# Decoder block with 32 experts: last gate-up weights ahead of the last down weights, row-group scatter, final norm's gain ahead of its root

## Chip, cores and metric

One core of one Trainium2 chip runs the whole program. The metric is device time of one execution in microseconds (us), lower is better.

## What is computed

One decoder block on 256 tokens of width 1024, all in float32: an adaLN-conditioned token mixer (gated convolution and differential attention), then a mixture of 32 experts with 4 taken per token, then a final RMSNorm. The change touches the second half:

```python
def rmsnorm(x, g):
    r = xf * lax.rsqrt(jnp.mean(xf * xf, axis=-1, keepdims=True) + EPS)
    return r * g
...
    logits = hf @ w_router + b_router; top 4 of 32, softmax over the 4
    gu = xb @ w_gate_up[e] + b_gate_up[e]          # 1024 x 2048 weights
    glu = minimum(gu[:, ::2], 7); lin = clip(gu[:, 1::2], -7, 7)
    act = glu * sigmoid(1.702 * glu) * (lin + 1)
    y = act @ w_down[e] + b_down[e]                # 1024 x 1024 weights
    out[token] += y * weight
...
    x = x + gate2 * moe(h)
return rmsnorm(x, normf_g)
```

## The kernel before, in words

The program is written for the five engines by hand; each engine's program is one list, and semaphores order them. The front (to about 285 us) computes modulation, projections, attention, the residual and the routing, with weights streamed from HBM. Then comes a loop over pairs of experts, 16 pairs, i = 2m + p being the expert.

**Buffers.** Expert weights come in slots of 2 MB (128 partitions x 4096 floats). Gate-up of an expert is four slots, down is two. There are ten slots: four for gate-up of even experts (0 to 3), two for down (4, 5, shared by all experts), four for gate-up of odd experts (6 to 9). In the order lists below `expert_86` holds slots 0 and 1, `expert_87` 2 and 3, `expert_88` 4 and 5, `expert_89` and `expert_90` 6 to 9.

**SyncE** (lines 452 to 628) issues all expert loads into one queue. `rest_of_next(i, parity)` waits until the two down slots of expert i are used (`down_used`) and loads down of i + 1 into them; `first_of_second` and `blocks_of_second` wait for `up_used` of expert i and load gate-up of i + 2. At the end the order is: down 29, gate-up 30, down 30, gate-up 31, down 31, each slot one transfer, and then four stores of the result.

**TensorE** (`pair`, lines 1067 to 1127). Per expert: `up`: the 1024 x 2048 product of up to 64 gathered tokens, 32 matmuls of 128 rows x 64 columns, moving 512, which the trace shows as 64 records (float32 takes two each) (L1087); in odd experts, after two of its eight steps, the transposes of the routing weights `wp` of the pair (L1079), which VectorE copies into `st`; in even experts `scatter(m)` (L1061): four matmuls with `st` (128 rows: 64 of each expert of the previous pair) and `y2` add the finished rows into the sum held in PSUM banks 4 to 7; `gather` (L1032) picks the tokens of the next expert; `gate_up_bias` (L1013) starts its sum, four matmuls of 32 rows; transposes of the activation (L1112) into bank 3; transposes of the gathered tokens (L1040); the down product into bank 3 (L1125), 16 matmuls.

**VectorE** (`pair`, L1766 on) clips and multiplies the activation (L1776 to L1785), scales the gathered tokens into `xg` (`tokens_in`, L1712, L1714), makes the next one-hot tables (L1700, L1756), and multiplies the down product by the gate `g2b` into `y2` (L1796, two instructions of 64x512). **ScalarE** does the sigmoid, reads the gathered tokens (L1312) and the transposed activation into `aT` (L1329).

**The end.** After the last down product: two L1796, four scatter matmuls with 64 rows (L1136) one after the other in the order `LAST_PARTS`, on ScalarE four squares with a row sum, one per bank (L1338), on GpSimd per token tile an addition of two halves, a scaling and a power (L644, L638, L640), on VectorE four products of sum, root and final gain (L1814), each followed by a 256 KB store (L627).

## Time and profile before

| what | value |
|---|---|
| median of 3 runs | 1202.04 us (1201.13 to 1202.29) |
| profiled execution | 1202.73 us, its span 1200.9 us |
| TensorE busy | 1148.3 us, 96% |
| VectorE, ScalarE busy | 427.1 us (36%), 208.7 us (17%) |
| moved by the transfers | 470.55 MB, mean 392 GB/s |
| granted TensorE clock, mean | 0.99 |

The profile is one execution; its times are microseconds from the span's start. The share of busy time says how full an engine was, the DMA share how full the 16 DMA engines were, and neither says by itself what a change is worth: for that one reads which wait ends last in the stretch concerned.

### The profile page before, as it was taken

Reading aid. Unit: us, or ns where it says so; the run is one execution under the profiler, and the core shown is the slowest. Engines: PE = TensorE matmul, PEld = TensorE weight load, DVE = VectorE, ACT = ScalarE, POOL = GpSimd, SP = SyncE. Lnnn points to the kernel's source line nnn. Section 1 sums busy time; section 2 is a strip of 40 time slices with the busy share of each in tenths; the row PEclk is TensorE's granted clock in tenths of the full one; section 3 lists DMA queues with packets and bytes.
Section 4 is the critical chain, followed back from the end, with each engine's and each line's share of the span. In section 5 each row is a group of like instructions: output and inputs, shape, how many; then the busy total and the mean of one; then the engine's idle time right before and its main releaser. Section 6 shows DMA issues by size and latency. Waiting matters only on the chain.

```text
span 1200.9 us, 14877 instructions
## 1 busy us (share of the span) xinstructions
PE 1148.3 (96%) x5981; PEld 534.5 (45%) x5981; DVE 427.1 (36%) x806; ACT 208.7 (17%) x333; POOL 21.0 (2%) x40
## 2 busy tenths in 40 slices
PE   7999999999999999999999999999999999999997
PEld 4787899984333333333333333323333333333332
DVE  4667776663233222222222222222322223222222
ACT  4346644341011010101010101010110101010001
POOL 1000010000000000000000000000000000000000
PEclk9999999999999999999999999989999999999999
DMA  9999456699999999999999999999999999999994
GB/s 337 394 359 338 167 194 240 254 387 382 393 436 427 430 434 427 431 433 427 432 433 427 432 433 427 426 429 430 428 414 434 428 430 434 428 430 433 423 428 204
DMA packets 52547, 470.55 MB, mean 392 GB/s; under 512 B 4399, under 2 KB 9980, under 8 KB 31526
## 3 DMA queue, kind: packets, MB, share of 16 engines
q1 hardware_dynamic: 50308, 467.99, 93.7%
q10 hardware_dynamic: 2210, 2.16, 0.6%
q8 instruction: 20, 0.33, 0.1%
q14 instruction: 9, 0.07, 0.0%
HBM read 469.08 MB, written 1.06 MB: 392 GB/s over the span
## 4 chain that ended last, share of the span: by engine, by line
PE 71%; DMA 22%; DVE 3%; ACT 2%; issue 1%; SPq 0%; ACTq 0%; DVEq 0%; POOLq 0%; POOL 0%
PE ps L1087 24%; PE ps L1125 16%; PE ps L855 14%; DMA expert<-in_w_gate_up 12%; DMA expert<-in_w_down 10%; PE ps L1061 5%; PE ps L1032 2%; PE ps L799 2%; PE ps L1013 1%; PE ps L1112 1%; ACT r_work L1329 1%; PE ps L712 1%; DVE r_v L1785 1%; PE ps L763 0%; DVE r_v L1782 0%
## 5 line engine op out<-in xcount | busy, mean ns | idle before, releaser
L1087 PE MATMUL ps<-expert,r_work 128*64 128x512 f32 x2048 | 449.8, 593 | 8.6 <-DMA expert<-in_w_gate_up 7.8
L1087 PEld LDWEIGHTS ps<-expert,r_work 128*64 128x64 f32 x2048 | 146.3, 137 | 295.2 <-issue 278.9
L1125 PE MATMUL ps<-expert,r_work 128*64 128x512 f32 x1024 | 237.4, 616 | 19.2 <-DMA expert<-in_w_down 10.8
L1776 DVE TENSOR_SCALAR r_v<-ps 128x512 f32<-128x512 f32 x32 | 22.1, 692 | 366.5 <-PE ps L1087 366.5
L1125 PEld LDWEIGHTS ps<-expert,r_work 128*64 128x64 f32 x1024 | 74.2, 141 | 160.4 <-issue 141.4
L1325 ACT ACTIVATE r_v<-r_v 128x512 f32<-128x512 f32 x32 | 20.2, 630 | 707.8 <-DVE r_v L1776 707.8
L1796 DVE TENSOR_TENSOR r_work<-ps,r_gb 64x512 f32<-64x512 f32 x64 | 44.0, 688 | 168.5 <-PE ps L1125 168.0
L1450 DVE TENSOR_TENSOR w_lo<-stage,w_hi 128x2048 fp32r<-128x2048 f32 x36 | 82.3, 2290 | 40.0 <-ACT w_hi L1183 40.0
L855 PE MATMUL ps<-x_hi,w_hi 128*128 128x256 f32 x304 | 87.3, 287 | 1.1 <-issue 1.0
L855 PE MATMUL ps<-x_lo,w_hi 128*128 128x256 f32 x304 | 86.0, 283 | 0.0
L855 PE MATMUL ps<-x_hi,w_lo 128*128 128x256 f32 x304 | 86.0, 283 | 0.0
L1183 ACT ACTIVATE w_hi<-stage 128x2048 fp32r<-128x2048 f32 x36 | 68.9, 1913 | 95.2 <-PE ps L855 63.4
L855 PEld LDWEIGHTS ps<-x_hi,w_hi 128*128 128x128 f32 x304 | 58.2, 192 | 7.5 <-issue 7.5
L1032 PE MATMUL ps<-x_sb,r_work 128*64 128x512 f32 x256 | 61.2, 599 | 0.0
L1712 DVE TENSOR_TENSOR r_work<-ps,small 128x256 f32<-128x256 f32 x64 | 27.0, 421 | 92.6 <-PE ps L1040 92.6
L1061 PE MATMUL ps<-r_work 128*128 128x512 f32 x128 | 59.2, 605 | 0.0
L855 PEld LDWEIGHTS ps<-x_lo,w_hi 128*128 128x128 f32 x304 | 58.3, 192 | 0.0
L855 PEld LDWEIGHTS ps<-x_hi,w_lo 128*128 128x128 f32 x304 | 58.3, 192 | 0.0
L1061 PEld LDWEIGHTS ps<-r_work 128*128 128x128 f32 x128 | 23.0, 189 | 35.9 <-issue 35.9
L1013 PE MATMUL ps<-r_cu,r_work 32*64 32x512 f32 x256 | 34.8, 613 | 0.0
L1032 PEld LDWEIGHTS ps<-x_sb,r_work 128*64 128x64 f32 x256 | 16.9, 136 | 39.7 <-issue 39.0
L1785 DVE TENSOR_TENSOR r_v<-r_v 128x512 f32<-128x512 f32 x32 | 33.5, 1047 | 1.1
(228 smaller groups left out, 878.5 us busy)
## 6 DMA issues: line engine op xcount, KB each, us to landing
expert<-in_w_gate_up SPq DMA_DIRECT2D x44, 4096.0 KB
expert<-in_w_down SPq DMA_DIRECT2D x64, 2048.0 KB, 18.5
expert<-in_w_gate_up SPq DMA_DIRECT2D x40, 2048.0 KB, 29.5
stage<-in_w_in SPq DMA_DIRECT2D x24, 1024.0 KB, 7.2
stage<-in_w_ada SPq DMA_DIRECT2D x16, 1024.0 KB, 8.9
ada_first<-in_w_ada SPq DMA_DIRECT2D x16, 256.0 KB, 6.6
ada_first<-in_w_ada SPq DMA_DIRECT2D x8, 512.0 KB, 11.6
stage<-in_w_o_attn SPq DMA_DIRECT2D x4, 1024.0 KB, 8.1
```

The source lines that it names most:

```text
L799: m = pe.matmul(ps[:, bank, side * S:side * S + S], w_slice, x_slice, start=(n == 0 and step == 0 and side == 0 and k == 0), stop=(n == 3 ...
L855: m = pe.matmul(out_ap, lhs, rhs, start=first, stop=last, skip_group_check=True)
L1013: pe.matmul(ps[CAP * g:CAP * g + CAP, j, :], sel[rows_of], bgu[rows_of, :], start=True, stop=False)
L1032: mm = pe.matmul(ps[CAP * half:CAP * half + CAP, 2, :], g_hot[:, t, :], x_sb[:, t, 512 * half:512 * half + 512], start=(t == 0), stop=(t = ...
L1061: pe.matmul(ps[:, 4 + 2 * t + half, :], st[:, t * P:t * P + P], y2[:, 512 * half:512 * half + 512], start=False, stop=False, skip_group_ch ...
L1087: mm = pe.matmul(ps[CAP * g:CAP * g + CAP, j, :], xg[:, 2 * (k % 4) + k // 4, :], buf[:, col:col + 512], start=False, stop=(k == KD - 1))
L1125: mm = pe.matmul(ps[CAP * half:CAP * half + CAP, 3, :], aT[:, ch, CAP * g:CAP * g + CAP], expert[n][:, col:col + 512], start=(q == 0), sto ...
L1183: act.activation(w_hi[n % 2], src, ACT.Copy).then_inc(hi_ready, 1)
L1450: v.tensor_tensor(w_lo[n % 2], src, w_hi[n % 2], ALU.subtract).then_inc(lo_ready, 1)
L1712: own.done(v.tensor_tensor(dst[:, qs], src[:, qs], per_chunk(a2, qs), ALU.mult))
L1785: v.tensor_tensor(act_sb.rearrange("p (c n) -> p n c", c=4), lin.rearrange("p (n c) -> p n c", c=4), sig.rearrange("p (n c) -> p n c", c=4 ...
L1796: ins = v.tensor_tensor(y2[CAP * p:CAP * p + CAP, 512 * half:512 * half + 512], ps[rows_in, 3, :], g2b[rows_in, 512 * half:512 * half + 51 ...
```

## The change

1. **Order of the last loads.** SyncE issues down 29, gate-up 30, gate-up 31, then down 30 in three pieces (2 MB, 1 MB, 1 MB) into slots 4 and 5, and down 31 in five pieces (three of 1 MB, two of 512 KB) into slots 0 and 1, which gate-up 30 has left. TensorE's last pair is written out: product 30, scatter, gather and transposes, product 31, half of down 30, transposes of activation 31 (into bank 2), the other half, a quarter of down 31 (into bank 0), scatter of expert 30, the rest of down 31, scatter of expert 31.
2. **Scatter by row group.** `y2` is now 128x512: rows 0 to 63 hold the first 512 columns of an expert's rows, rows 64 to 127 the others. `wp` holds the same 64 columns twice, so that its transpose `st` has them in both row groups. There is a scatter for every expert, four matmuls of 64 rows, alternating between the row groups, and the transposes of `wp` and the copy to `st` (two buffers) happen for every expert. The gate `g2h`, b_down and its scaling are laid out the same way. L1796's two instructions become one of 128x512.
3. **Final norm.** ScalarE squares 128x1024 at once, one per token tile. VectorE multiplies the sum by the final gain while GpSimd makes the root (two steps, no addition). Then ScalarE scales tile 0 by the root, VectorE tile 1, each in two halves with a store behind each.

```diff
-LAST_PARTS = [(0, 0), (1, 0), (0, 1), (1, 1)]
+LAST_PIECES = [((0, 4), (4, 6), (6, 8)), ((0, 2), (2, 4), (4, 6), (6, 7), (7, 8))]
...
-        y2 = r_work[:, 512:1536]
-        st = r_work[:, 1536:1792]
+        y2 = r_work[:, 512:1024]
+        st = [r_work[:, 1536:1792], r_work[:, 1152:1408]]
+        aT_last = r_work[:, 0:512].rearrange("p (c n) -> p c n", c=4)
...
+            def last_down(p):
+                for n, (first, end) in enumerate(LAST_PIECES[p]):
+                    j = first // 4
+                    if p == 0:
+                        sp.wait_ge(down_used, 4 * ahead_of_final + 2 + j + 1)
+                    else:
+                        sp.wait_ge(up_used, 2 * UP_SLOTS * final + j + 1)
+                    cols = slice(D * (first - 4 * j), D * (end - 4 * j))
...
+                    sp.dma_start(dst[:, cols], src).then_inc(piece_landed[p][n], 16)
+
+            rest_of_next(2 * ahead_of_final, 0)
             for p in range(2):
-                rest_of_next(2 * ahead_of_final + p, p)
                 first_of_second(2 * ahead_of_final + p, p, True)
-            rest_of_next(2 * final, 0)
-            for n in range(2 * T):
-                t, cols = n // 2, slice(512 * (n % 2), 512 * (n % 2) + 512)
-                sp.wait_ge(y_out, n + 1)
-                sp.dma_start(out_dram[t, :, cols], x_sb[:, t, cols]).then_inc(stored, 16)
+            for p in range(2):
+                last_down(p)
...
             for t in range(T):
-                pool.wait_ge(fin_sumsq, 2 * t + 2)
-                root_of_halves(t).then_inc(r_fin_ready, 1)
+                pool.wait_ge(fin_sumsq, t + 1)
+                root(stat[:, 2 + t:3 + t], stat[:, 4 + t:5 + t], D, t).then_inc(r_fin_made, 1)
...
-            def scatter(m):
-                pe.wait_ge(st_ready, m + 1)
-                pe.wait_ge(y_ready, 2 * m + 1)
+            def scatter(weights, end):
                 for t in range(T):
                     for half in range(2):
-                        pe.matmul(ps[:, 4 + 2 * t + half, :], st[:, t * P:t * P + P],
-                                  y2[:, 512 * half:512 * half + 512], start=False, stop=False,
-                                  skip_group_check=True)
+                        rows_of = slice(CAP * half, CAP * half + CAP)
+                        mm = pe.matmul(ps[:, 4 + 2 * t + half, :], weights[rows_of, t * P:t * P + P], y2[rows_of, :],
+                                       start=False, stop=end, skip_group_check=True)
...
+            def pair(m):
                 for p in range(2):
                     i = 2 * m + p
+                    up_product(i, p, m, False)
+                    pe.wait_ge(st_ready, i + 1)
                     pe.wait_ge(y_ready, i + 1)
+                    scatter(st[1 - p], False)
+                    next_tokens(i + 1)
+                    turn_act(i, 3)
+                    turn_gathered(i + 1)
...
             with pe.Fori(0, final) as m:
-                pair(m, False)
-            pair(final, True)
...
+                pair(m)
+            up_product(2 * final, 0, final, True)
+            pe.wait_ge(st_ready, 2 * final + 1)
+            pe.wait_ge(y_ready, 2 * final + 1)
+            scatter(st[1], False)
+            next_tokens(2 * final + 1)
+            turn_act(2 * final, 3)
+            turn_gathered(2 * final + 1)
+            up_product(2 * final + 1, 1, final, True)
+            pe.wait_ge(aT_ready, 2 * final + 1)
+            last_down_pieces(0, 0, 1)
+            pe.wait_ge(st_ready, 2 * final + 3)
+            turn_act(2 * final + 1, 2)
+            last_down_pieces(0, 1, len(LAST_PIECES[0]))
+            pe.wait_ge(aT_ready, 2 * final + 2)
+            last_down_pieces(1, 0, 1)
+            pe.wait_ge(y_ready, 2 * final + 2)
+            scatter(st[0], False)
+            last_down_pieces(1, 1, len(LAST_PIECES[1]))
+            pe.wait_ge(last_rows, 1)
+            scatter(st[1], True)
...
+            for t in range(T):
+                act.wait_ge(last_scatter, 2 * t + 2)
+                if t:
+                    act.wait_ge(fin_sumsq, t)
+                act.activation(r_cu[:, 0:D], ps[:, 4 + 2 * t:6 + 2 * t, :].rearrange("p b n -> p (b n)"), ACT.Square,
+                               accum_out=stat[:, 4 + t:5 + t]).then_inc(fin_sumsq, 1)
+            act.wait_ge(fin_gain, 1)
+            act.wait_ge(r_fin_made, 1)
+            for half in range(2):
+                cols = slice(512 * half, 512 * half + 512)
+                act.activation(x_sb[:, 0, cols], x_sb[:, 0, cols], ACT.Copy, scale=stat[:, 2:3]).then_inc(y0_out, 1)
...
-                    if p == 0:
-                        v.wait_ge(st_ready, m + 1)
+                v.wait_ge(wp_turned, i + 1)
                 for t in range(T):
-                    ins = v.tensor_scalar(wp[:, t, CAP * p:CAP * p + CAP], iota, posm[:, t, bass.ds(e, 1)],
+                    ins = v.tensor_scalar(wp[:, t, :].rearrange("p (h n) -> p h n", h=2),
+                                          iota.unsqueeze(1).broadcast_to([P, 2, CAP]), posm[:, t, bass.ds(e, 1)],
                                           comb[:, t, bass.ds(e, 1)], ALU.is_equal, ALU.mult)
...
+            def final_gain(t):
+                v.wait_ge(fin_sumsq, t + 1)
+                v.tensor_tensor(x_sb[:, t, :], ps[:, 4 + 2 * t:6 + 2 * t, :].rearrange("p b n -> p (b n)"), nfb,
+                                ALU.mult).then_inc(fin_gain, 1)
+
             v.wait_ge(nf_landed, 16)
...
+            final_gain(0)
+            final_gain(1)
+            v.wait_ge(fin_gain, 2)
+            v.wait_ge(r_fin_made, 2)
+            for half in range(2):
+                cols = slice(512 * half, 512 * half + 512)
+                v.tensor_scalar(x_sb[:, 1, cols], x_sb[:, 1, cols], stat[:, 3:4], None, ALU.mult).then_inc(y1_out, 1)
```

**TensorE, the last expert before:** from product 31 (slots in `expert_89`, `expert_90`) to the end of its program.

```order
L1087 MATMUL ps<-expert_89,r_work 64x512 x8
L1074 REGISTER_ALU
L1079 MATMUL ps<-cst,r_work 128x128 x2
L1087 MATMUL ps<-expert_89,r_work 64x512 x8
L1087 MATMUL ps<-expert_90,r_work 64x512 x16
L1095 REGISTER_ALU
L1098 MATMUL ps<-r_work 128x512 x4
L1112 MATMUL ps<-cst,r_v 128x128 x4
L396 ISA
L1125 MATMUL ps<-expert_88,r_work 64x512 x16
L1136 MATMUL ps<-r_work 128x512 x4
```

Behind product 31 stand a scatter, the transposes and a whole down product. Down 30 had its place ahead of product 31.

**TensorE, the same stretch in the changed kernel:** from the last half of product 31.

```order
L1104 MATMUL ps<-expert_90,r_work 64x512 x16
L1114 MATMUL ps<-expert_88,r_work 64x512 x8
L1123 MATMUL ps<-cst,r_v 128x128 x4
L1114 MATMUL ps<-expert_88,r_work 64x512 x8
L1114 MATMUL ps<-expert_86,r_work 64x512 x4
L1080 MATMUL ps<-r_work 128x512 x4
L1114 MATMUL ps<-expert_86,r_work 64x512 x12
L1080 MATMUL ps<-r_work 128x512 x4
```

Down 30 (`expert_88`) has moved behind product 31, and down 31 reads `expert_86`. Transposes and a scatter stand between the pieces.

**SyncE, the last loads of the changed kernel:** from the last gate-up slots of expert 31 (`expert_90`) to the stores. L626 and L628 are waits, the first for `down_used`, the second for `up_used`.

```order
L468 DMA expert_90<-in_w_gate_up 128x4096
L626 ISA
L633 ISA
L633 DMA expert_88<-in_w_down 128x4096
...
L633 DMA expert_88<-in_w_down 128x2048
...
L633 DMA expert_88<-in_w_down 128x2048
L628 ISA
L633 ISA
L633 DMA expert_86<-in_w_down 128x2048
```

Before, two loads `expert_88<-in_w_down 128x4096` stood ahead of the four of `expert_89` and `expert_90`, and two more behind them.

## Rows read from the trace of the kernel before

**Rows 1.** The page: the chain that ended last, by engine.

```profile
PE 71%; DMA 22%; DVE 3%; ACT 2%; issue 1%; SPq 0%; ACTq 0%; DVEq 0%; POOLq 0%; POOL 0%
```

**Rows 2.** Busy time by stretch: engines with instructions, clock, DMA share, GB/s.

```profile
320.00:400.00 80.00, 78.22 (x372) 27.52 (x370) 22.14 (x49) 8.04 (x11) 0.00 (x0) 1.00 1.01 432
...
990.00:1105.00 115.00, 106.24 (x494) 36.18 (x492) 29.73 (x66) 9.86 (x14) 0.00 (x0) 1.00 1.00 430
```

**Rows 3.** Timeline of SyncE's queue: start, duration of the row, issues.

```profile
311.56 3.76 SPq L467 DMA_DIRECT2D expert<-in_w_down  x2
...
475.64 3.75 SPq L467 DMA_DIRECT2D expert<-in_w_down  x2
...
530.29 3.91 SPq L467 DMA_DIRECT2D expert<-in_w_down  x2
```

**Rows 4.** The chain that ended last, first expert: start, us, what.

```profile
284.53 0.48 PE ps L1040 x4
...
286.06 13.95 PE ps L1087 x64
300.01 3.63 PE ps L1061 x8
303.64 1.87 PE ps L1032 x8
305.51 1.02 PE ps L1013 x8
306.52 0.60 PE ps L1112 x4
...
318.40 0.37 PE ps L1079 x2
```

**Rows 5.** The same chain, from the end of down 29 on.

```profile
1134.26 0.02 issue
...
1136.82 38.00 DMA expert<-in_w_gate_up
1174.82 0.04 issue
1174.86 3.65 PE ps L1087 x16
...
1183.49 7.11 PE ps L1125 x32
...
1191.36 3.71 PE ps L1136 x8
...
1196.99 0.75 DVE x_sb L1814
```

**Rows 6.** Busy time by stretch, around the down product of expert 0.

```profile
311.00:312.00 1.00, 1.00 (x8) 0.37 (x6) 0.00 (x0) 0.00 (x0) 0.00 (x0) 1.00 0.07 16
```

**Rows 7.** Who waited for whom in the loop: us in total, times, longest.

```profile
PE ps L1112 <- DVE r_v L1785: 6.9, 15, 0.5
```

**Rows 8.** Busy time by stretch, in the tail.

```profile
1182.00:1183.00 1.00, 0.73 (x5) 0.42 (x4) 0.00 (x0) 0.23 (x1) 0.00 (x0) 1.00 0.58 246
...
1199.00:1200.00 1.00, 0.00 (x0) 0.00 (x0) 0.00 (x0) 0.00 (x0) 0.00 (x0) 0.50 1.00 373
```

**Rows 9.** Timeline, the last quarter of product 30: start, us; idle before it.

```profile
1144.81 3.65 PE L1087 MATMUL ps<-expert,r_work 128*64 128x512 f32 x16 [0.27 <-DMA expert<-in_w_gate_up]
```

**Rows 10.** Busy time by stretch, in the front.

```profile
0.00:100.00 100.00, 91.08 (x632) 69.94 (x633) 60.02 (x84) 44.12 (x65) 6.72 (x10) 1.00 1.00 368
```

**Rows 11.** Instructions of 1024 columns: busy us, mean ns, idle before.

```profile
L1154 ACT ACTIVATE r_xn<-x_sb 128x1024 f32<-128x1024 f32 x2 | 2.1, 1048 | 1.4 <-DMA x_sb<-in_x 1.4
L1348 DVE TENSOR_SCALAR r_xn<-x_sb,small 128x1024 f32<-128x1024 f32 x2 | 1.4, 747 | 0.0
L1509 DVE COPY r_gb<-ps 128x1024 f32<-128x1024 f32 x2 | 2.4, 1219 | 0.0
```

**Rows 12.** Timeline, first square and last root.

```profile
1192.52 0.60 ACT L1338 ACTIVATE r_cu<-ps 128x512 f32<-128x512 f32 x1 [9.16 <-PE ps L1136]
...
1196.14 0.19 POOL L638 TENSOR_SCALAR small<-small 128x1 f32<-128x1 f32 x1
```

211 lines of the change are left out of this document (107 added, 104 removed).

## The prediction

> **What bounds the kernel now.** I read the page first: TensorE is busy 96% of the span (the table above), and the chain that ended last is 71% TensorE and 22% weight transfers [rows 1]. Neither number says which of the two sets the pace, so the next view is the table of stretches [rows 2]: the DMA share is 1.01 at 432 GB/s from 320 to 400 us, where TensorE is busy 78.22 of 80 us, and 1.00 at 430 GB/s from 990 to 1105, where TensorE is busy 106.24 of 115. The stretches between read 1.00 or 1.01 too. The transfers never pause there; TensorE does. The loop is bound by the weight stream, and what counts is (a) where the stream has holes, (b) when its last byte lands, (c) what runs after that.
>
> (a) SyncE's issues of down weights, one pair of experts apart, come 54.65 us apart while buffers are still full (475.64, 530.29) [rows 3]. That is TensorE's own pace for a pair; the stream's is 25.2 MB at 0.430 MB/us, 58.5. Fifteen pairs lie between the first gate-up product at 286.06 and that of expert 30 at 1134.3 [rows 4, 5], 848.2 us; at 54.65 each it would be 819.8. So **28.4 us of the loop is TensorE waiting for data**. The stream itself has a hole from about 311 us, share 0.07 [rows 6]: SyncE has waited for the down product of expert 0 to free a buffer (issue at 311.56 [rows 3]).
>
> (b) In the tail, the last gate-up slot is seen at 1174.82 (1136.82 + 38.00) and the stream falls off between 1182 and 1183 us, 0.58 share [rows 5, 8]. The two down slots of expert 31 come after the gate-up: 4.19 MB at 0.428 MB/us are 9.8 us, so they stop streaming at 1182.6, and that gate-up stopped at 1172.8, seen 2.0 us later. From gate-up 30 (1144.81) to gate-up 31 six slots pass, 5.0 us each [rows 5, 9].
>
> (c) After 1174.86 everything is a chain: the last quarter of the product, scatter, transposes, all of down 31 (7.11), gain multiply, scatter, squares, root, final norm, store: TensorE's down product ends at 1183.49 + 7.11 = 1190.60 [rows 5], the span at 1200.90. The data was there 6 us earlier.
>
> **The change, part by part.**
>
> *Scatter in row groups.* Now one scatter a pair, four matmuls with 128 rows of weights: 3.63 us [rows 4]. After it, one per expert: four matmuls with 64 rows, alternately rows 0 to 63 and 64 to 127, into different banks. The trace has no such pair. Bounds: the gate-up bias is four matmuls of 32 rows in different row groups, and it takes 1.02 us where four in turn take 3.63 [rows 4]; 64-row matmuls that share one row group take 3.71 (L1136 at the end [rows 5]). I take the first reading, two at a time: half of 3.63 is 1.82, and about 0.1 for the part at the switch that isn't halved: **1.93 us**. The upper end is 3.63. Wp is turned for each expert, not each pair: +0.37 in the even one [rows 4]. In the odd one the new 1.93 covers the wait of TensorE for the activation, 6.9 us over 15 times, 0.46 each [rows 7]. A pair becomes 54.65 - 1.70 + 0.37 + 1.93 - 0.46 = 54.8. Fifteen times +0.14 is 2 us of the 28.4 us of waiting: **nothing**. Were that cover gone it would cost 2 us.
>
> The bias row shows four row tiles in 1.02 us against 3.63 for the same number of records in turn, 3.6 times as fast; the scatter goes by that. The Trainium skill (TensorE: Matmul & The Clock Gate, Measured speedup vs the span model) has 3.07 for four tiles of 32 rows. By that rate a scatter would take 1.82 x 4/3.07 = 2.4 us, an estimate by that page, and with three of them in the tail the total would be 1198 instead of 1196.5; in the loop the difference would still hide.
>
> *The hole at 311 us.* Down 0 of the even expert comes 1.70 - 0.37 = 1.33 us sooner, so its slot is refilled sooner and the hole, which costs between 1.5 and 2.5 us, shrinks: **-1.3 us on every later landing**. The refills behind it have cover: from 320 us the share is 1.01 [rows 2], and TensorE frees its buffers there at the old times, +0.14 us a pair. Bounds: 0 and -1.7.
>
> *Order of the last loads.* SyncE now issues gate-up 31 before down 30, and both last down matrices in pieces; those of 30 wait for the down product of 29 (its end is at 1134.26 [rows 5]), those of 31 for the first quarters of product 30, 3.5 and 7 us later, when more than 20 us of stream are queued. No hole. The total of bytes is the same, so the stream ends at 1182.6 - 1.3 = 1181.3, plus about 0.3 for the smaller pieces (two of 512 KB at 368 GB/s, the front's rate, for 428 [rows 10]); the last piece is seen at **1183.6**. Gate-up 31 is seen at 1174.8 - 9.8 - 1.3 = 1163.7; down 30 at 1168.6, 1171.1, 1173.5; down 31 at 1175.9, 1178.4, 1180.8, 1182.1, 1183.6.
>
> TensorE then, from the end of product 30 at 1144.81 - 1.33 + 3.65 = 1147.1: scatter 1.93, gather 1.87, bias 1.02, transposes 0.60 bring it to 1152.5 [rows 4]. The gathered tokens are turned and scaled; down 30 used to cover that wait and no longer does. From these transposes to the product it took 1.53 us at the start (284.53 to 286.06 [rows 4]); with 0.2 for the switch after the scatter that makes 1154.2. Product 31 takes 13.95 + 0.37 [rows 4]: **1168.5**, all its data there. Down 30 begins with its first piece at 1168.6; half of it takes 3.55: 1172.15; act transposes 0.60: 1172.8; the other half: 1176.4; the first quarter of down 31, 1.77: 1178.15; scatter 1.93: 1180.1; the other three quarters 5.3: 1185.4, plus 0.3 for switches: **1185.7**. Each later piece has landed 0.5 to 3 us before it is wanted, so TensorE, not the stream, ends last here. Against 1190.60 that is -4.9.
>
> *After the last product.* Now 10.3 us (1190.60 to 1200.90). After: gain multiply, one instruction of 128x512 for two of 64x512; the first of them alone stood before the scatter (1190.60 to 1191.36 [rows 5]): 0.8 again, 1186.5. First two banks 1.16 later (1191.36 to 1192.52 [rows 5, 12]): 1187.7. Two squares of 128x1024 at 1.05 [rows 11], with 0.26 and 0.17 around them, for four at 0.86: 1190.2 (a gain of 0.9). The root has one POOL step fewer, 0.85 (1196.14 to 1196.99 [rows 5, 12]), to 1191.05, but VectorE meanwhile multiplies the gains of the second 1024 columns, 1.22 [rows 11], to 1191.4: **the root is hidden, this multiply is late instead**. Then two scalings from SBUF, 0.4 each by the 747 ns of a 1024-column one [rows 11]: 1192.3. From the end of the last DVE instruction to the end of the span it took 2.5 (1196.99 and two of 0.7): 1194.8. But four stores of 256 KB now leave within 1.4 us, at 373 GB/s [rows 8] they need 2.8; begun near 1191.9 and with about 0.8 to the end of the span that is 1195.5. I take **1195.4**, 9.7 after the last product: -0.6.
>
> The front's edits (b_down in two loads, the gain of y2 as 128x512 for 32x1024, gates copied in two halves) cost a few tenths on VectorE beside TensorE's work: nothing; without the cover 0.2.
>
> Sum: 1200.9 -> 1195.4, of it -1.3 hole, -3.6 order and pieces, -0.6 end. The profiled execution took 1202.73 for its span of 1200.9; the median of the runs is 1202.04, 0.69 lower. So 1197.2 with a profile, **1196.5** as the median.
>
> **Rivals.**
> 1. *Row groups run one after another* (the other side). Scatter stays 3.63 and there are two: a pair is 54.65 + 0.37 + 3.63 - 0.46 = 58.2. It decides from 28.4/15 = 1.9 us a pair: 3.54 x 15 = 53, so TensorE becomes the bound and product 30 starts at 286.06 + 15 x 58.2 = 1159 instead of 1134.3, 25 later. What the forecast gains behind that point, some 4 us, goes into three serial scatters (5 us): span 1227, median **1228**. For it: only that L1136's 64-row matmuls, which share one row group, run serially. Against it: the bias, four row groups into two banks, in 1.02 us [rows 4]. 6%.
> 2. *Small pieces are slow.* The front's transfers of 1 MB and less ran at 368 GB/s with a DMA share of 1.00 [rows 10]. The 6.3 MB that come in pieces would take 17.1 for 14.7 us, the last landing at 1185.7 instead of 1183.3 and the last eighth behind it, 0.9, at 1186.6; with a wait or two on the way 1187, and the median **1197.8**. Against it: behind a full queue the pieces have no gap of their own. 12%. The Trainium skill (DMA: Bandwidth & Descriptors, Bandwidth) gives 341 GB/s for a transfer of 1 MB by itself; by that, an estimate, the last landing would be 1.3 us later still, and the total 1199.
> 3. *The hole does not shrink and the exposed wait is longer*: everything 1.3 to 2 later, 1198 to 1198.5. 12%.
> 4. *The reorder does not do what it says*: transfers of one queue share the engines, so gate-up 31 lands no earlier. The even 5.0 us a slot speaks against it. Only the end's 0.6 and the hole are left: 1200.5 to 1202. 6%.
>
> **How the numbers follow.** Forecast 64%, rivals 6, 12, 12, 6. The range takes in the forecast's bounds (hole -1.7, stores not limiting, no time for switches: -0.4, -0.6, -1, and 0.5 for how a median stands to one execution: 1194.0) and rivals 2 and 3 with part of 4: 1194.0 to 1200.5. A measurement of this kernel tells 0.2%, 2.4 us, from no change, so faster is below 1199.6: 0.84; same 0.09 (rival 4, 2 and 3 together); slower 0.07 (rival 1 and a little of 4).
>
> **What would show it.** Scatter of 8 records in about 1.9 us; issues 54.6 to 55 us apart early; DMA share 1.00 in the loop, a smaller hole at 310; product 31 done near 1169; last down matmul near 1185.7, under 3 us after the last landing; squares of 1.05; last y scaling near 1192.3. Scatters of 3.6 us, or a share below 1.00 in mid-loop, make the prediction wrong.

## The result, and the profile after

The changed kernel takes 1199.12 us (median of 17 runs, 1198.10 to 1200.69), the kernel before 1201.78 on the same chip (17 runs, 1200.83 to 1202.51): ratio 0.9979, 95% interval 0.9972 to 0.9985. That is 2.66 us less, where 5.5 had been forecast. The time lies in the range given and the direction is right; the gain is a little under half of the forecast's. The profiled execution took 1199.26 us for a span of 1197.5.

The page of the changed kernel: the chain that ended last, and the row of its scatter.

```profile
PE 64%; DMA 30%; ACT 2%; SPq 1%; DVE 1%; issue 1%; DVEq 0%; ACTq 0%
...
L1080 PE MATMUL ps<-r_work 64*128 64x512 f32 x264 | 65.6, 615 | 0.8 <-DVE r_work L1858 0.8
```

The scatter is 8 records a time, 264 in all, and in the chain below it takes 1.92 us wherever it stands (forecast 1.93).

Stretches of the changed kernel: the place of the old hole, the loop, then the loads in pieces (engines with instructions, clock, DMA share, GB/s).

```profile
311.00:312.00 1.00, 1.00 (x6) 0.30 (x4) 0.00 (x0) 0.00 (x0) 0.00 (x0) 1.00 0.98 377
600.00:900.00 300.00, 286.18 (x1364) 96.58 (x1362) 74.42 (x168) 27.70 (x39) 0.00 (x0) 1.00 1.01 430
1170.00:1175.00 5.00, 5.00 (x28) 1.74 (x26) 3.04 (x4) 1.23 (x2) 0.00 (x0) 1.00 1.01 421
1175.00:1180.00 5.00, 5.00 (x26) 1.67 (x24) 0.69 (x1) 0.00 (x0) 0.00 (x0) 1.00 1.00 412
1181.00:1182.00 1.00, 1.00 (x6) 0.34 (x6) 0.00 (x0) 0.00 (x0) 0.00 (x0) 1.00 0.42 168
```

Where 16 GB/s flowed between 311 and 312 us [rows 6] there are now 377, and the loop still runs at a share of 1.01 [rows 2]. The last pieces run at 421 and 412 GB/s, not at the 368 of the front [rows 10], and the stream falls off one microsecond earlier than before [rows 8].

The timeline of the changed kernel: SyncE's issues of down weights, the start of product 31, and the end.

```profile
310.94 3.76 SPq L468 DMA_DIRECT2D expert<-in_w_down  x2
...
476.05 3.75 SPq L468 DMA_DIRECT2D expert<-in_w_down  x2
...
531.03 3.75 SPq L468 DMA_DIRECT2D expert<-in_w_down  x2
...
1155.63 3.65 PE L1104 MATMUL ps<-expert,r_work 128*64 128x512 f32 x16 [0.97 <-DVE r_work L1772]
...
1190.23 2.35 DVE L1873 TENSOR_TENSOR x_sb<-ps,r_gb 128x1024 f32<-128x1024 f32 x2 [2.86 <-ACT r_cu L1385]
...
1192.24 0.96 SPq L643 DMA_DIRECT2D out<-x_sb  x2
...
1193.24 0.95 SPq L647 DMA_DIRECT2D out<-x_sb  x2
```

The issues stand 54.98 us apart (forecast 54.8; before 54.65 [rows 3]). The first of them comes 24.32 us behind product 0 (286.62 below), before 25.50 behind it (311.56 and 286.06 [rows 3, 4]): the 1.2 us that close the hole.

The chain that ended last in the changed kernel: product 0, then everything from the last wait for data on.

```profile
286.62 3.65 PE ps L1104 x16
...
1077.55 36.61 DMA expert<-in_w_gate_up
1114.20 7.09 PE ps L1104 x32
1121.29 1.92 PE ps L1080 x8
...
1127.44 7.09 PE ps L1114 x32
1134.53 3.43 PE ps L1104 x16
1138.33 10.45 PE ps L1104 x48
1148.78 1.92 PE ps L1080 x8
...
1155.63 3.65 PE ps L1104 x16
1159.65 10.45 PE ps L1104 x48
1170.10 3.43 PE ps L1114 x16
...
1179.42 1.92 PE ps L1080 x8
1181.34 5.33 PE ps L1114 x24
...
1187.43 1.18 PE ps L1080 x4
1188.63 1.12 ACT r_cu L1385 x2
1189.81 0.43 issue
1190.23 2.37 DVE x_sb L1873 x2
1192.62 0.49 DVE x_sb L1883
```

Read from below. The last piece of weights is no longer in the chain: the stream is over near 1181.5 and TensorE works until 1186.67, as the forecast had it. But the last wait for data is not where the forecast had it either. It is the second 4 MB block of gate-up 29, seen at 1114.16, and from 1114.20 to 1186.67 TensorE's chain of 72.47 us has only two short waits in it, for ScalarE (0.28, before 1127.44; the transposes of the gathered tokens fill the rest of that gap) and for VectorE (0.97, before 1155.63). For comparison the same place of the kernel before, in its timeline (the number in brackets is the idle time ahead):

```profile
1086.23 7.09 PE L1087 MATMUL ps<-expert,r_work 128*64 128x512 f32 x32 [2.65 <-DMA expert<-in_w_gate_up]
...
1112.00 10.54 PE L1087 MATMUL ps<-expert,r_work 128*64 128x512 f32 x48
1122.37 1.89 PE L1032 MATMUL ps<-x_sb,r_work 128*64 128x512 f32 x8
...
1134.07 10.47 PE L1087 MATMUL ps<-expert,r_work 128*64 128x512 f32 x48
```

There TensorE's last wait of this kind was in the *even* expert, 2.65 us; product 29 ran without one. In the changed kernel product 29 waits (1.49 us, until 1114.20).

One more difference lies in the middle of the loop. A stretch of the kernel before, granted clock third from the end:

```profile
540.00:800.00 260.00, 245.47 (x1104) 83.16 (x1102) 66.74 (x148) 22.84 (x32) 0.00 (x0) 0.96 1.00 430
```

The granted clock fell there five times to its lower level for a few microseconds, each time behind a stretch in which TensorE had stood partly idle (it was busy 0.27 of the 2 us from 552 to 554, and the clock was 0.50 from 556 to 558). In the changed kernel the same stretch reads 1.00, and so it does in E1. The transfers ran at a share of 1.00 all the while, so the loop, which waits for data anyway, gained nothing that these traces show.

### The profile page after: what moved, and what is told of

Same layout as the page of the kernel before. It is cut to its first block, busy times and chain, and to the rows that moved or that the text cites. A ratio compares the mean times of both kernels' runs of the same rounds, so it can differ in the third digit from the quotient of the medians.

```text
span 1197.5 us, 15173 instructions
## 1 busy us (share of the span) xinstructions
PE 1146.1 (96%) x6133; PEld 528.3 (44%) x6133; DVE 413.7 (35%) x792; ACT 209.3 (17%) x331; POOL 18.7 (2%) x38
## 4 chain that ended last, share of the span: by engine, by line
PE 64%; DMA 30%; ACT 2%; SPq 1%; DVE 1%; issue 1%; DVEq 0%; ACTq 0%
PE ps L1104 22%; DMA expert<-in_w_down 19%; PE ps L1114 15%; PE ps L875 14%; DMA expert<-in_w_gate_up 9%; PE ps L1080 3%; PE ps L1052 3%; PE ps L1033 2%; DMA ada_first<-in_w_ada 2%; PE ps L1123 1%; ACT r_work L1375 1%; PE ps L732 1%; SPq L489 1%; PE ps L819 1%; PE ps L1096 1%
## 5 line engine op out<-in xcount | busy, mean ns | idle before, releaser
L1104 PEld LDWEIGHTS ps<-expert,r_work 128*64 128x64 f32 x2048 | 144.3, 137 | 288.9 <-issue 274.7
L1114 PE MATMUL ps<-expert,r_work 128*64 128x512 f32 x1024 | 228.9, 596 | 20.9 <-DMA expert<-in_w_down 14.4
L1114 PEld LDWEIGHTS ps<-expert,r_work 128*64 128x64 f32 x1024 | 71.5, 137 | 156.6 <-issue 132.6
L1861 DVE TENSOR_TENSOR r_work<-ps,r_gb 128x512 f32<-128x512 f32 x30 | 20.7, 691 | 147.2 <-PE ps L1114 147.2
L1080 PE MATMUL ps<-r_work 64*128 64x512 f32 x264 | 65.6, 615 | 0.8 <-DVE r_work L1858 0.8
L1831 DVE COPY r_work<-ps 128x256 f32<-128x256 f32 x32 | 13.6, 424 | 97.2 <-PE ps L1096 97.2
L1080 PEld LDWEIGHTS ps<-r_work 64*128 64x128 f32 x264 | 22.7, 186 | 43.2 <-issue 41.5
```

The source lines that it names most:

```text
L1080: mm = pe.matmul(ps[:, 4 + 2 * t + half, :], weights[rows_of, t * P:t * P + P], y2[rows_of, :], start=False, stop=end, skip_group_check=True)
L1104: mm = pe.matmul(ps[CAP * g:CAP * g + CAP, j, :], xg[:, 2 * (k % 4) + k // 4, :], buf[:, col:col + 512], start=False, stop=(k == KD - 1))
L1114: mm = pe.matmul(ps[CAP * half:CAP * half + CAP, bank, :], turned[:, ch, CAP * g:CAP * g + CAP], buf[:, col:col + 512], start=(q == 0), st ...
L1861: v.tensor_tensor(y2, ps[:, 3, :], g2h, ALU.mult).then_inc(y_ready, 1)
```

## Experiments

None of them leaves out a part of the computation. One thing is needed to read them: the times of one kernel spread over up to 4.4 us (E12), and profiled executions that share the loop differ in when the same data is seen (the second block of gate-up 29 at 1113.41 us in E3, at 1116.88 in E4); all that comes behind the last wait moves with it. The two segments behind it hardly move: in executions whose last data wait is that block, TensorE's chain from there to the end of the last down product repeats to 0.05 us. What follows to the end of the span repeats to 0.1 in kernels with the same norm (10.7 to 10.8; E2 and E9, with 10.6 and 10.5, are the exceptions). So each row has both segments of the profiled execution beside the medians, and verdicts of less than a microsecond go by the segments. They have a limit: they come from one execution each (the fastest of its kernel for E3 and E7, the slowest for E4 and E9), and say what hangs on TensorE behind the last wait there, not what the median gains.

| kernel | median, before beside it | ratio, 95% | last data wait seen | to the end of the last down product | from there to the end of the span |
|---|---|---|---|---|---|
| before | 1201.78 | | 1174.82 | 15.78 | 10.3 |
| the change | 1199.12, 1201.78 | 0.9979 (0.9972 to 0.9985) | 1114.16 | 72.5 | 10.8 |
| E1 rows only | 1200.73, 1201.60 | 0.9996 (0.9987 to 1.0005) | 1173.82 | 15.55 | 10.3 |
| E2 old order | 1202.17, 1201.60 | 1.0002 (0.9993 to 1.0011) | 1172.64 | 17.2 | 10.6 |
| E3 old norm | 1198.26, 1201.60 | 0.9976 (0.9966 to 0.9985) | 1113.41 | 72.5 | 10.4 |
| E4 root first | 1198.80, 1201.60 | 0.9975 (0.9965 to 0.9985) | 1116.88 | 72.5 | 9.7 |
| E5 2 MB slots | 1201.57, 1201.67 | 0.9997 (0.9988 to 1.0006) | 1147.57 | 41.6 | 10.8 |
| E6 late scatter | 1198.53, 1201.67 | 0.9972 (0.9961 to 0.9982) | 1113.54 | 72.0 | 10.8 |
| E7 whole loads | 1200.31, 1201.67 | 0.9989 (0.9980 to 0.9998) | 1177.23 | 9.3 | 10.8 |
| E8 other order of matmuls | 1199.01, 1201.67 | 0.9974 (0.9964 to 0.9985) | 1113.96 | 72.5 | 10.8 |
| E9 last slots | 1197.83, 1201.29 | 0.9965 (0.9952 to 0.9978) | 1145.89 | 41.6 | 10.5 |
| E10 = E6 + E4 | 1197.51, 1201.29 | 0.9968 (0.9956 to 0.9980) | 1113.82 | 72.0 | 9.7 |
| E11 = E9 + E10 | 1197.75, 1201.29 | 0.9968 (0.9956 to 0.9980) | 1169.15 | 16.9 | 10.0 |
| E12 4 MB down | 1207.95, 1201.29 | 1.0048 (1.0034 to 1.0061) | 1123.57 | 72.5 | 10.7 |

### The change taken apart: E1, E2, E3

E1 has the row-group scatter alone, with the old order of loads and pairs and the old norm.

```diff
-            for p in range(2):
-                last_down(p)
+            rest_of_next(2 * ahead_of_final + 1, 1)
...
+            rest_of_next(2 * final, 0)
...
-            up_product(2 * final, 0, final, True)
+            pair(final, True)
```

> Only the row-group scatter; load order, squares, root and final product as before. My theory: the scatter takes 1.92 us, the hole at 311 us is smaller, the last gate-up slot is seen about 1.3 us earlier than before (1173.5 instead of 1174.8), the down product ends near 1188.9 for 1190.6; total about 0.9 us faster than before. Rival (row groups do not matter, all of the gain is the order): same as before within 0.3 us.

The chain of E1, the last down product (all of it behind the last activation).

```profile
1182.26 7.11 PE ps L1098 x32
```

Gate-up 31 is seen 1.0 us sooner than before (1173.82 for 1174.82 [rows 5]), the last down product ends 1.2 sooner (1189.37 for 1190.60), and so does the span (1199.7 for 1200.9): in the old order the smaller hole arrives at the end, nearly whole. The medians say 0.87, inside the noise of the ratio.

E2 is E1 with the new norm.

```diff
-            for p in range(2):
-                last_down(p)
+            rest_of_next(2 * ahead_of_final + 1, 1)
...
+            rest_of_next(2 * final, 0)
```

> The change with the loads and the last pair in the old order, whole slots. My theory: order and pieces are worth 186.7 against 188.9 at the end of the last down product, 2.2 us; so about 0.5 us faster than before, and, since the new final norm is no better than the old, no faster than the kernel with the row groups alone. Rival (the new norm is worth its 0.6 us): 1.5 us faster than before.

The last down product of E2 in the chain, and below it the stretch in which it ran (granted clock third from the end):

```profile
1181.07 8.80 PE ps L1098 x32
```

```profile
1181.00:1190.00 9.00, 8.78 (x32) 2.70 (x32) 0.10 (x1) 0.00 (x0) 0.00 (x0) 0.81 0.02 7
```

The row says why this median cannot be set against E1's: the same 32 matmuls took 8.80 us instead of 7.11, at a granted clock of 0.81 on average. From 1177 to 1181, while the last activation was made, TensorE had been busy 1.88 of 4 us. E1 was busy 2.06 of 4 at that place (1178 to 1182) and kept 1.00. E2's 11 times reach from 1200.27 to 1204.15, where E1's reach from 1200.44 to 1203.09. The executions tell the two cases apart by their mean granted clock over the whole span: E2's five at 0.998 or 0.999 have a median of 1200.67, its six at 0.996 one of 1202.88; E1's nine at 0.998 or 0.999 have 1200.71. So this dip costs about 2 us, and at the full clock E2 and E1 are level: the new norm gains nothing, as expected. Its segment is 10.6, with E1's 10.3.

E3 is the change with the old norm: four squares of 512 columns, a root of three steps, one product of sum, root and gain per half.

```diff
-                act.activation(r_cu[:, 0:D], ps[:, 4 + 2 * t:6 + 2 * t, :].rearrange("p b n -> p (b n)"), ACT.Square,
-                               accum_out=stat[:, 4 + t:5 + t]).then_inc(fin_sumsq, 1)
+                act.activation(junk2, ps[:, 4 + n, :], ACT.Square,
+                               accum_out=stat[:, 4 + 2 * half + t:5 + 2 * half + t]).then_inc(fin_sumsq, 1)
...
-                root(stat[:, 2 + t:3 + t], stat[:, 4 + t:5 + t], D, t).then_inc(r_fin_made, 1)
+                root_of_halves(t).then_inc(r_fin_made, 1)
...
-            final_gain(0)
-            final_gain(1)
+                v.scalar_tensor_tensor(out=x_sb[:, t, cols], in0=ps[:, 4 + n, :], scalar=stat[:, 2 + t:3 + t],
+                                       in1=nfb[:, cols], op0=ALU.mult, op1=ALU.mult)
```

> The change with the final norm as before: four squares of 512, root in three steps, then scalar_tensor_tensor. My theory: VectorE's two products of 1024 columns are what ends last in the new norm, and the four stores then crowd; the old norm ends 10.4 us after the last down product instead of 10.8: total 3.1 us faster than before, 0.4 faster than the change. Rival (new norm is a gain of 0.6): 2.1 us faster than before.

TensorE's segment is that of the change, 72.5; behind it, 10.4 us for the change's 10.8. The new norm *costs* 0.4 in this segment. From E1 to E3 only the order and the pieces differ: their medians are 2.5 us apart (1200.73 and 1198.26), where the forecast had 3.6.

### The norm: E4

E4 keeps the long squares and the short root, and drops the multiplication ahead of the root: the root first, then one instruction per half on VectorE.

```diff
-                v.tensor_tensor(x_sb[:, t, :], ps[:, 4 + 2 * t:6 + 2 * t, :].rearrange("p b n -> p (b n)"), nfb, ALU.mult).then_inc(fin_gain, 1)
+                v.wait_ge(r_fin_made, t + 1)
+                v.scalar_tensor_tensor(out=x_sb[:, t, cols], in0=ps[:, 4 + n, :], scalar=stat[:, 2 + t:3 + t],
+                                       in1=nfb[:, cols], op0=ALU.mult, op1=ALU.mult)
```

> The change with squares of 1024 and the root in two steps kept, but each half as one scalar_tensor_tensor from PSUM after the root, all on VectorE, no product ahead of it. My theory: stores leave from 1191.5 on instead of 1192.2, the last y is ready at the same 1193.5, and the end comes 2.5 us behind it: 1.5 us faster than the change, 4.1 faster than before. Rival (multiplying ahead of the root pays): slower than the change by 0.5 to 1 us.

The end of E4 in its timeline:

```profile
1193.87 2.73 DVE L1869 SCALAR_TENSOR_TENSOR x_sb<-ps,small,r_gb 128x512 f32<-128x512 f32 x4 [3.77 <-POOL small L660]
...
1194.64 1.00 SPq L643 DMA_DIRECT2D out<-x_sb  x2
```

9.7 us for 10.8, all of the 1.1 that the forecast lost behind the last product. The medians do not show it: E4 is 2.80 us below the kernel before, the change 2.66, where 4.1 had been expected, and E4's nine times reach from 1197.26 to 1200.92. What the root first is worth thus stands on the segment, here and in E10. The reader who looks at VectorE alone finds the opposite: its last instruction ends 7.2 us behind the last down product here (1193.87 + 2.73 - 1189.39) and 6.8 in the change (1193.50 - 1186.67). What decides is the stores. From the transfers' view, issues of the result (KB each, median us from issue to landing), first of the change, then of E4:

```profile
out<-x_sb SPq DMA_DIRECT2D x4, 256.0 KB, 2.7
```

```profile
out<-x_sb SPq DMA_DIRECT2D x4, 256.0 KB, 2.1
```

And the beginning and the end of the stores in stretches, of the change and then of E4:

```profile
1193.00:1193.50 0.50, 0.00 (x0) 0.00 (x0) 0.50 (x2) 0.00 (x0) 0.00 (x0) 1.00 0.82 303
1196.00:1196.50 0.50, 0.00 (x0) 0.00 (x0) 0.00 (x0) 0.00 (x0) 0.00 (x0) 0.50 0.07 29
```

```profile
1195.50:1196.00 0.50, 0.00 (x0) 0.00 (x0) 0.50 (x2) 0.00 (x0) 0.00 (x0) 0.50 0.98 369
1198.00:1198.50 0.50, 0.00 (x0) 0.00 (x0) 0.00 (x0) 0.00 (x0) 0.00 (x0) 0.50 0.51 189
```

The 1 MB streams without a pause in both. In E4 it begins 6.1 us behind the last down product, is through after 2.8 and the span ends 0.85 later. In the change it begins 6.3 behind, runs at full rate until 1196, and a few packets trickle behind it (29 GB/s, then 4); the span ends at 1197.5. A store takes 2.7 us to land in the median instead of 2.1, and the same holds for the other kernels: 2.1 where the last step is one product of sum, root and gain (before, E1, E3, E4, E10; 2.3 in E11), 2.7 or 2.8 in all that multiply the gain ahead (the change, E2, E5 to E9, E12). The median hides what happens. The first store lands after 2.1 us in the change too; the two of tile 0 take 2.1 and 2.6, those of tile 1 2.9 and 3.3. The four are issued within 1.5 us (from 1192.2 to 1193.7), in E4 within 2.0 (1194.6 to 1196.6), while each needs some 0.68 us at 385 GB/s. So in the change they queue behind one another, which by itself costs no time: the stream has no gap. What costs time is the trickle behind it. Of the 1.1 us 0.2 is the later start of the stream, and most of the rest the trickle, until about 1196.7. Why it occurs, no run tells. The change has two engines writing the result, and a kernel with that alone was not run; E11 has one engine and the root first, and its stores of tile 1 still took 2.5 to 2.8, so the number of engines alone does not explain it.

### The stretch ahead of the last wait: E5, E9, E12

E5 loads and awaits gate-up in the loop slot by slot, 2 MB each, for two blocks of 4 MB.

```diff
-                for b in range(2):
-                    sp.wait_ge(up_used, UP_SLOTS * i + 2 * b + 2)
-                    load_block(b, (i + 2) % E, parity)
+                for j in range(UP_SLOTS):
+                    sp.wait_ge(up_used, UP_SLOTS * i + j + 1)
+                    load_slot(j, (i + 2) % E, parity)
```

> The change with every gate-up weight of the loop loaded and awaited in slots of 2 MB instead of blocks of 4 MB. My theory: what ends late in the change is TensorE's chain behind its last wait for data, the second 4 MB block of gate-up 29 (1114.20); half of that block is there 4.9 us sooner, so product 29 needs no stop and ends 1.5 us earlier, and the whole chain with it: product 30 ends near 1147.3, last down product near 1185.2; 1.5 us faster than the change, 4.1 faster than before. Rival (the landing of the last pieces sets the end): no faster than the change.

The loop of E5 as one stretch, the same stretch of the change, and below them the first piece of E5's chain behind the last data wait:

```profile
330.00:1100.00 770.00, 743.42 (x3542) 252.13 (x3542) 192.48 (x438) 68.39 (x97) 0.00 (x0) 1.00 1.01 428
```

```profile
330.00:1100.00 770.00, 743.71 (x3547) 252.58 (x3544) 193.04 (x440) 68.39 (x97) 0.00 (x0) 1.00 1.00 430
```

```profile
1147.62 3.65 PE ps L1097 x16
```

The finer waits took the block of gate-up 29 out of the chain, but over the loop the stream runs at 428 GB/s for 430, which over 770 us is between 2 and 5 us, as both are rounded: the last slot of gate-up 30 is seen at 1147.57, where E9 below, with 4 MB blocks, sees it at 1145.89, and what the waits gave is gone. The expectation that the stream would hold its rate was wrong. It takes the long stretch to see this: from 600 to 900 us alone E9 reads 428 as well.

E9 does it for one block each of experts 28 and 29 alone.

```diff
+                load_block(0, (i + 2) % E, p)
+                for j in (2, 3):
+                    sp.wait_ge(up_used, UP_SLOTS * i + j + 1)
+                    load_slot(j, (i + 2) % E, p, into=half_landed[p][j - 2])
```

> The change with blocks of 4 MB kept in the loop, and only the second block of gate-up 28 and 29 loaded as two slots of 2 MB, each with a semaphore of its own. My theory: the loop's stream keeps its 430 to 431 GB/s, which it lost with 2 MB slots everywhere, and TensorE no longer stops in the middle of product 29: product 29 ends 1.5 us sooner, and with it the last down product: 1.5 us faster than the change, 4.1 faster than before. Rival (the stream's own landing sets the end within 0.5 us of TensorE): 0.5 us faster than the change.

The chain of E9, the first piece behind its last data wait:

```profile
1145.93 3.65 PE ps L1120 x16
```

Product 29 now runs through without a wait, and the last one is for gate-up 30's last slot: the data-bound case that the forecast took for granted. The median is 3.46 us below the kernel before for 2.66; the intervals (0.9952 to 0.9978, and 0.9972 to 0.9985) overlap, so a gain over the change is likely and not shown. The profiled execution was the slowest of E9's five.

E12 goes the other way, down weights in one transfer of 4 MB, issued when both slots are used.

```diff
-                for j in range(TWICE, NSLOT):
+                sp.wait_ge(down_used, 2 * i + 2)
+                src = w_down[0, (i + 1) % E, :, :].rearrange("(j p k) n -> p j (k n)", j=2, k=4)
+                sp.dma_start(blocks[2][:, :].rearrange("p (j n) -> p j n", j=2), src).then_inc(down_landed[0], 32)
```

> The change with both down slots of an expert in the loop as one transfer of 4 MB (two rows of 16 KB a partition), issued when both are used. Theory A (the size of a transfer sets the stream's rate, as the slots of 2 MB suggested): a third of the bytes gains what two thirds lost, 1 to 1.5 us faster than the change. Theory B (the length of a row, 32 KB in a block and 16 KB in a slot, sets it): the same as the change within 0.5 us. A wait of TensorE for the later landing of the first half would show as idle time in front of the down product.

Stretches of E12: the front of the loop, its middle, and one microsecond in which the stream stands still.

```profile
284.00:318.00 34.00, 32.88 (x158) 11.67 (x158) 10.44 (x28) 3.44 (x5) 0.00 (x0) 1.00 0.82 330
600.00:900.00 300.00, 289.98 (x1362) 98.15 (x1360) 70.91 (x162) 24.65 (x35) 0.00 (x0) 0.98 0.99 420
```

```profile
886.00:887.00 1.00, 1.00 (x6) 0.30 (x4) 0.14 (x1) 0.00 (x0) 0.00 (x0) 1.00 0.00 0
```

Slower by 6.7 us, against both theories. The change has 370 GB/s from 284 to 318 us and 430 from 600 to 900. The load goes out only when the second slot is used, so the hole at 311 us grows, worth some 3 us of stream (40 GB/s less over 34 us). And new holes open in the middle of the loop: nothing is transferred from 859 to 860 and from 886 to 888 us, and the load of down weights goes out at 859.35 and 887.05, where the down products end. TensorE is busy all through these holes, so it was the queue that had run out of loads, since the next one waited for the second slot. The granted clock also dips between 530 and 800 us, as in the kernel before; there the stream keeps 430. So the run shows what a later issue costs. Whether a 4 MB transfer of down weights would stream faster, which theories A and B were about, it leaves open.

### TensorE's own chain: E6, E7, E8

E6 moves the scatter behind product 30 to where TensorE waits for VectorE, ahead of product 31.

```diff
-            scatter(st[1], False)
             next_tokens(2 * final + 1)
             turn_act(2 * final, 3)
             turn_gathered(2 * final + 1)
+            scatter(st[1], False)
```

> The change, but in the last pair the scatter of expert 29's rows stands behind the transposes of the gathered tokens, where TensorE now waits 0.97 us for VectorE's scaling. My theory: 0.97 less the wait for the activation that the scatter hid, some 0.25: 0.7 us faster than the change, the product of expert 31 starting 0.7 us sooner. Rival (the landing of the last pieces sets the end): no faster.

The chain of E6 ahead of product 31:

```profile
1154.55 3.58 PE ps L1104 x16
```

TensorE's segment shrinks from 72.5 to 72.0, so time saved on TensorE behind the last wait comes off its chain in full. Not all of the 0.97 comes back, since the transposes now wait for the activation (they start at 1151.52).

E7 loads the last down weights in whole slots.

```diff
-LAST_PIECES = [((0, 4), (4, 6), (6, 8)), ((0, 2), (2, 4), (4, 6), (6, 7), (7, 8))]
+LAST_PIECES = [((0, 4), (4, 8)), ((0, 4), (4, 8))]
```

> The change with the last two down matrices in whole slots of 2 MB, the new order kept. My theory: the first slot of down 31 is seen at about 1178.4, the second at 1183.4, so the down product ends near 1187.4 instead of 1186.7: the pieces are worth 0.7 us; total 1.9 us faster than before. Rival (small pieces cost bandwidth and whole slots land sooner): the same as the change or faster.

The chain of E7:

```profile
1137.60 39.63 DMA expert<-in_w_down
...
1177.37 3.65 PE ps L1114 x16
```

Now a load of down weights ends the last wait. In the same execution the block of gate-up 29 was seen at 1113.58, from there it is 73.0 us for the change's 72.5: whole slots cost 0.46, so the pieces do what they are for. That is a low price, since this was the fastest of E7's eleven executions (1199.08 to 1201.59). The medians have E7 1.36 below the kernel before and the change 2.66, so the pieces are worth some 1.3 us there, for the 0.7 expected; that fits an end set by data, which comes later in a slower execution, though no such execution was profiled. E7's stream moved 428 GB/s from 1170 to 1180, where the pieces move 417; its stream ends over 1 us earlier, but whole slots are used only when all of each is there.

E8 issues the loop's scatters row group by row group (both token tiles of the first, then both of the second) instead of alternating.

```diff
-                for t in range(T):
-                    for half in range(2):
+                order = [(t, half) for t in range(T) for half in range(2)]
+                for t, half in order if end else [(0, 0), (1, 0), (0, 1), (1, 1)]:
```

> The change with the four scatter matmuls in another order: both token tiles of row group 0, then both of row group 1 (the very last scatter unchanged). My theory: matmuls overlap only where neighbours use different row groups, so a scatter takes three steps instead of two, 2.8 us for 1.92; the loop hides it, and the three scatters behind the last wait for data cost 0.86 each: 2.6 us slower than the change, as slow as before. Rival (the order of issue does not matter): 1.9 us a scatter, no slower.

In E8's chain the scatter behind product 29 takes 1.93 us for 1.92 (start 1121.10): the order in which the four are issued doesn't matter here. That row groups run side by side is shown by the 1.92 against 3.63 [rows 4]; that the alternation brings it about is not.

### Put together: E10, E11

E10 is E6's scatter with E4's norm, E11 is that with E9's slots.

```diff
-            scatter(st[1], False)
             next_tokens(2 * final + 1)
...
+                v.scalar_tensor_tensor(out=x_sb[:, t, cols], in0=ps[:, 4 + n, :], scalar=stat[:, 2 + t:3 + t],
```

> The late scatter and the root ahead of one scalar_tensor_tensor per half together. From the profiles, 0.55 us less up to the last down product and 1.1 us less behind it: 1.6 us faster than the change, 4.3 faster than before. If the norm's order does not matter: 0.5 us faster than the change.

Both segments of E10 show their gain (72.0 and 9.7), and its median is 3.8 us below the kernel before. Against the change it is 1 us, which the overlapping intervals don't settle; of one execution each, the segments say it.

```diff
+                    load_slot(j, (i + 2) % E, p, into=half_landed[p][j - 2])
...
-            scatter(st[1], False)
             next_tokens(2 * final + 1)
```

> Last slots, late scatter and root first together. If they add up: 3.1 us faster than the change, 5.7 faster than before. The last piece, seen near 1183.4, with its 0.9 us of product then stands only 0.3 us ahead of TensorE, so some of it may be lost to waiting: at least 2 us faster than the change.

The chain of E11:

```profile
1129.20 39.95 DMA expert<-in_w_down
...
1169.29 3.65 PE ps L1130 x16
```

The gains don't add up. With TensorE ahead everywhere the first load of down 30 is the one that is waited for, 2 us behind its place in the stream, and the last down product ends at 1186.08, where E10's ended at 1185.80. The kernel is then near the stream's pace, and the medians of E9, E10 and E11 lie within 0.4 us of each other.

## Why the forecast was half right

By its own steps, against the profiled execution of the changed kernel.

1. **Scatter by row group: right.** 1.92 us for 1.93; pairs of 54.98 for 54.8; the loop keeps its share of 1.01. What the forecast called 28.4 us of waiting for data was read too high: the trace has 17.7 us of waits of TensorE for weights between 286 and 1135 us (10.8 for down, 6.9 for gate-up), and about 10 us more went to the lower clock (0.96 of 260 us, the row above), which the forecast did not look at. In the change the waits are 21.9 us (14.4 and 7.5) at a clock of 1.00. The loop had room enough either way. Rival 1 (3.63 each, 1228 us) did not occur. The rate that the Trainium skill gives for four tiles of 32 rows (TensorE: Matmul & The Clock Gate, Measured speedup vs the span model: 3.07) does not carry over to two tiles of 64: that estimate was 2.4 us, and the run has 1.92, 1.89 times as fast as 3.63. The measurement decides.

2. **The hole at 311 us: right, for the stream.** The down load comes 1.2 us sooner, forecast 1.33. In E1 the last gate-up is seen 1.0 sooner. How much of it an execution keeps varies: from 284 to 318 us the kernel before moved 355 GB/s, the change 370, and the experiments with the same order of issues there between 351 (E4) and 371 (E6). The front's edits cost nothing, as forecast: product 0 starts between 285.44 and 286.62 in the thirteen executions that have them, before at 286.06.

3. **"From the end of product 30 at 1144.81 - 1.33 + 3.65 = 1147.1": here it failed.** Product 30 ended at 1148.78, 1.7 later. The forecast moved a landing by 1.33 and let TensorE follow, as if TensorE had been waiting there. The row it used showed 0.27 us of waiting [rows 9]; take away 1.33 of landing and only 0.27 can come back, since TensorE is the next bound at once. And TensorE had not become earlier. Its last wait is for the 4 MB block of gate-up 29, and behind it now stands a scatter that the odd expert did not have. The timelines of both kernels show it: before, gather at 1122.37 and product 30 at 1134.07, 11.70 us; after, the scatter starts at 1121.22 (the chain has 1121.29) and product 30 at 1134.36, 13.14 us. That is 1.44 more, the scatter's 1.92 less the 0.46 that it hides. Product 29 ends 1.15 us earlier, which fits the smaller hole, and product 30 starts 0.29 later. The forecast priced the scatters by the pair ("Fifteen times +0.14 is 2 us of the 28.4 us of waiting: nothing"). That held for the pair (+0.33 measured), and not for the odd half of it, by which the loop is left. E9 shows the other side: with the block's wait gone, product 30 is data-bound. What stays open is how much of this an execution pays, since the stream's place differs by 3 us between executions; E9's median points to 0.8 us, within noise.

4. **Order and pieces: right in kind.** From product 30's end on, the forecast had 38.6 us to the end of the last down product and it took 37.9: product 31 starts 6.85 behind (7.1), runs 14.47 (14.3), and the down products with scatter and transposes take 16.57 (17.2), no piece awaited. So of the 1.7 lost in step 3 there is 1.0 left at 1186.67 for 1185.7. Rival 4 did not occur: product 31 found all its data there. Nor did rival 2: the pieces stream at 417 GB/s, not 368, and E7 shows them worth 0.46 in its fastest execution and some 1.3 by the medians. The Trainium skill (DMA: Bandwidth & Descriptors, Bandwidth) has 341 GB/s for 1 MB by itself; behind a full queue the trace has 412 to 421.

5. **"9.7 after the last product": failed.** It took 10.8. The squares came out as forecast (1.02 each), the first of VectorE's products 0.4 us late (a wait of 0.43 at 1189.81 for which the profile shows no releaser), the two took 2.35 to 2.37, and the last scaling ended at 1193.50, not 1192.3. The forecast had put the first product at once behind the first sum and so the second at 1191.4; it ended at 1192.6. Yet that is not what ended the span: the stores began to stream 6.3 us behind the last down product (forecast 6.2), and 2.8 and 0.8 as forecast would have made 9.9; the trickle of packets behind the stream took the rest. The term that was missing is thus 0.9 us between the stream at full rate and the last landing. E3 and E4 have 10.4 with the old norm and 9.7 with the root first. The forecast called the long multiply "late instead" and still counted a gain of 0.6; there is a loss of 0.4 to 0.5.

6. **The sum.** Its base was a profiled execution of 1202.73, 0.95 above the median of the 17 runs (1201.78); the profiled execution after lies only 0.14 above its own. So 2.1 us of the miss in the span are steps 3 and 5 (1.0 and 1.1), 0.5 is the step from profile to median (0.7 taken, 0.14 found), and 0.3 is that the median of three runs stood 0.26 above that of 17: 2.9 together, 5.54 - 2.66.

Rival 3 (the exposed wait longer, 1198 to 1198.5) was nearest in time, yet not in cause: the hole did shrink. No rival had TensorE set the pace where the loop ends.

## What to carry to other kernels

A landing that moves earlier by x is worth, at each place, no more than the idle time that the trace shows in front of it; look for the last real wait and add up everything on the engine behind it, per expert and not per pair. Where transfers are awaited in big blocks, the block's last byte is where the engine and the stream meet, and work added behind it can count although the loop as a whole waits for data: here the added scatter put 1.44 us between that block and the next product. At the end of a kernel, read when the first store starts and how the stores stream, not when the last arithmetic is done: counted from the last down product, root first gave the last result 0.4 us later and ended the span 1.1 us sooner. And a segment priced in one execution is not yet a median: look at where that execution stands among its kernel's times.

## What the hardware showed

- Four matmuls of 64 rows over two row groups take 1.92 us in either issue order (E8); in one row group 3.71 [rows 5].
- From 330 to 1100 us a stream of 2 MB transfers behind a full queue ran at 428 GB/s, one of 4 MB and 2 MB mixed at 430 (E5, the change).
- VectorE's first instruction of the final norm starts 0.43 us after its queue was released in the change and every experiment but E9 and E11, and 0.07 after in those two; no run tells why.
- Four stores of 256 KB, issued within 2.0 us, landed 2.1 us behind their issue each (E4); issued within 1.5 us they took 2.1, 2.6, 2.9 and 3.3 (the change), with up to 385 GB/s in between in both and a trickle of 29 and 4 GB/s at the end of the second.
- TensorE's granted clock fell to 0.50 at five places between 550 and 800 us in the kernel before, each behind partly idle time, and at none in the change; the stream kept 430 GB/s over that stretch in both.
- E2's last down product ran at a granted clock of 0.81 on average, with nearly the same idle time ahead of it as E1, which had 1.00. The granted clock has two levels, 1.2 and 2.4 GHz, so it spent part of that stretch at the lower one. The dip is worth about 2 us of the run's time.
